# A 31-tap depthwise convolution on TensorE: from diagonal weights and VectorE taps to replicated taps in 32-column tiles

**Trace summary.** How to read it: one execution, slowest core, us unless ns; L and a number is a source line. 1 busy time by engine, 2 the same in 40 slices (tenths; PEclk the granted TensorE clock), 3 DMA queues, 4 the chain that set the end, 5 groups by cost and what they waited for, 6 DMA issues and landing times.

```text
span 854.1 us, 11614 instructions; the slowest of 8 cores (851.1 to 854.1 us)
## 1 busy us (share of the span) xinstructions
PE 790.0 (92%) x3868; PEld 367.8 (43%) x3868; DVE 373.7 (44%) x581; ACT 233.2 (27%) x493; POOL 124.5 (15%) x159
## 2 busy tenths in 40 slices
PE   1489898987899999899999999999999999999996
PEld 1344343433444444344444444444444444444442
DVE  2967766856744545873111121344431111211332
ACT  3722122123633235552111111332221111112111
POOL 1100100000011012112333333000022222200000
PEclk9999999999799999999999999999999999999998
DMA  9862520202033325779999999511158888830111
GB/s 221 231 97 37 87 25 2 25 0 26 1 38 32 31 26 81 142 123 146 129 124 120 112 112 115 59 68 57 49 76 78 79 76 80 78 31 25 50 50 74
DMA packets 124064, 64.33 MB, mean 75 GB/s; under 512 B 113457, under 2 KB 113457, under 8 KB 124006
## 3 DMA queue, kind: packets, MB, share of 16 engines
q0 software_dynamic: 118880, 44.57, 47.1%
q1 hardware_dynamic: 5126, 19.02, 6.6%
HBM read 91.37 MB, written 8.39 MB: 117 GB/s over the span
## 4 chain that ended last, share of the span: by engine, by line
PE 82%; DVE 8%; issue 4%; ACT 3%; DMA 3%; SPq 0%; DVEq 0%; ACTq 0%
PE bank L348 50%; PE bank L665 18%; PE bank L477 7%; PE bank L632 5%; DVE sb_acc L467 3%; DMA sb_y<-x 3%; PE bank L399 1%; DVE sb_diag L422 1%; PE bank L309 1%; DVE sb_xnT L312 1%; DVE sb_xn L301 1%; PE bank L513 0%; DVE sb_h L605 0%; ACT sb_zsq L505 0%; ACT sb_tmpA L446 0%
## 5 line engine op out<-in xcount | busy, mean ns | idle before, releaser
L348 PE MATMUL bank<-sb_xn2T,sb_wr 128*128 128x512 bf16 x1408 | 304.2, 379 | 0.0
L348 PEld LDWEIGHTS bank<-sb_xn2T,sb_wr 128*128 128x128 bf16 x1408 | 137.7, 98 | 165.9
L688 DVE TENSOR_TENSOR sb_actb<-bank,sb_sring 128x512 bf16<-128x512 f32 x88 | 60.9, 691 | 237.0 <-PE bank L348 233.8
L665 PE MATMUL bank<-sb_w_down,sb_actb 128*128 128x512 bf16 x704 | 153.4, 379 | 0.0
L348 PE MATMUL bank<-sb_xnT,sb_wr 128*128 128x512 bf16 (+1 forms) x768 | 147.1, 346 | 0.0
L686 ACT ACTIVATE sb_sring<-bank 128x512 f32<-128x512 f32 x88 | 52.5, 597 | 243.3 <-PE bank L348 243.3
L665 PEld LDWEIGHTS bank<-sb_w_down,sb_actb 128*128 128x128 bf16 x704 | 68.5, 98 | 81.5 <-issue 0.3
L348 PEld LDWEIGHTS bank<-sb_xnT,sb_wr 128*128 128x128 bf16 x768 | 66.1, 98 | 76.1 <-issue 1.5
L477 PE MATMUL bank<-sb_g_bf,sb_diag 128*128 128x512 bf16 x384 | 88.4, 389 | 8.9 <-ACT sb_g_bf L451 8.9
L467 DVE SCALAR_TENSOR_TENSOR sb_acc<-sb_g,sb_parT,sb_acc 128x512 f32<-128x512 f32 x96 | 72.1, 751 | 25.2 <-ACT sb_acc L463 16.2
L216 POOL DMA_DIRECT2D sb_wr<-w_gate x44 | 38.5, 875 | 250.2 <-PE bank L348 241.4
(11 more groups left out here) (80 smaller groups left out, 482.4 us busy)
## 6 DMA issues: line engine op xcount, KB each, us to landing
sb_wr<-w_gate POOLq DMA_DIRECT2D x44, 256.0 KB, 5.8
sb_wr<-w_up POOLq DMA_DIRECT2D x44, 256.0 KB, 5.8
sb_y<-x SPq DMA_DIRECT2D x8, 1024.0 KB, 9.5
sb_h<-x POOLq DMA_DIRECT2D x16, 512.0 KB, 5.5
out<-sb_h SPq DMA_DIRECT2D x16, 512.0 KB, 2.6
sb_w_down<-w_down POOLq DMA_DIRECT2D x22, 256.0 KB, 6.2
sb_wr<-w_in POOLq DMA_DIRECT2D x20, 256.0 KB, 5.7
sb_w_out<-w_out POOLq DMA_DIRECT2D x4, 512.0 KB, 5.4
```

Source lines behind the costliest of these rows:

```text
L348: fns = [(lambda e, k=k: e.matmul(banks[b][:, 0:ncol], wring[slot][:, k, :], act_T[:, k, col0:col0 + ncol], start=(k == 0), stop=(k == KD ...
L665: fns = [(lambda e, f=f, b=b, dh=dh: e.matmul(banks[b][:, :], actb[:, f, j * 128:(j + 1) * 128], w_down[:, f, dh * 512:(dh + 1) * 512], st ...
L688: P.op("dve", lambda e, bu=bu, sr=sr, f=f, t2=t2: e.tensor_tensor(out=actb[:, f, t2 * 512:(t2 + 1) * 512], in0=banks[bu][:, :], in1=sring[ ...
```

**Old kernel.**

| | before |
|---|---|
| median of 2 runs | 857.17 us (856.14 to 858.2) |
| profiled execution, time | 855.68 us |
| its slowest core, span | 854.1 us |
| spans of the 8 cores | 851.1 to 854.1 us |
| PE busy | 790.0 us (92%) |
| DVE busy | 373.7 us (44%) |
| ACT busy | 233.2 us (27%) |

**Task.**

```python
def mixer(xn, w_in, conv_a_w, conv_b_w, conv_b_bias, ln_b_gain, ln_b_bias, w_out):
    h = jnp.einsum("btd,de->bte", xn, w_in)
    b_gate, c_gate, h_a, glu_val, glu_gate = jnp.split(
        h, [W_A, 2 * W_A, 3 * W_A, 3 * W_A + W_B], axis=-1)
    y_a = b_gate * causal_depthwise_conv(c_gate * h_a, conv_a_w)
    g = glu_val * jax.nn.sigmoid(glu_gate)
    z = causal_depthwise_conv(g, conv_b_w) + conv_b_bias.astype(g.dtype)
    y_b = jax.nn.silu(layer_norm(z, ln_b_gain, ln_b_bias))
    y = jnp.concatenate([y_a, y_b], axis=-1)
    return jnp.einsum("bte,ed->btd", y, w_out)
...
def reference(...):
    ...
        mix = mixer(rms_norm(h, pre_mix_norm[l]), ...)
        h = h + rms_norm(mix, post_mix_norm[l])
        ff = swiglu(rms_norm(h, pre_ffn_norm[l]), w_gate[l], w_up[l], w_down[l])
        h = h + rms_norm(ff, post_ffn_norm[l])
    return h[:, N_META:, :]
```

**Patch.**

`g` is written straight to bfloat16. For each of the four sub-blocks of 32 channels, four copies of its rows, each shifted by one time step more, are stacked on the 128 partitions of `grep` by DMAs from SBUF to SBUF, 16 per channel block. A matmul then contracts over 32 channels times 4 taps into 32 output channels; 8 of them cover 32 taps (the last weight is zero), and the four sub-blocks stand at four column positions of the array. All taps are on TensorE, and ScalarE adds the bias as it empties the bank. The projections of block cc+1 are issued ahead of the convolution of block cc, and its copies behind it. In the diff below, "..." stands for lines of the old path B that are removed and for unchanged lines. The tap weights also come in as a rearranged array `wrep`.

```diff
+    wrep_d = din("wrep", [128, 4 * 32])
...
-    g_bf = [sb(m1, "g_bf%d" % i, [128, GOFF + S], BF16, R) for i in range(2)]
-    diag2 = [sb(m1, "diag%d" % i, [128, 25, 128], BF16, R) for i in range(2)]
+    GW = GOFF + S + 2
+    g_bf = [sb(m1, "g_bf%d" % i, [128, GW], BF16, R) for i in range(2)]
+    WG = S + 28
+    grep = sb(m1, "grep", [128, 4, GW], BF16, R)
+    Wall = [sb(m1, "Wall%d" % i, [128, 32, 32], BF16, R) for i in range(2)]
+    wrep_sb = sb(m1, "wrep_sb", [128, 4, 32], F32, R)
+    Jt = sb(m1, "Jt", [128, 64], F32, R)
+    Jb = sb(m1, "Jb", [128, 32], BF16, R)
...
     acc = [sb(m1, "acc_%d" % i, [128, 512], F32, R) for i in range(2)]
...
+
+    P.dma("sp", lambda e: e.dma_start(out=wrep_sb[:, :, :].rearrange("p c k -> p (c k)"), in_=wrep_d), "setup_wrep",
+          w=["wrep"])
+    P.op("dve", lambda e: e.tensor_tensor(out=Jt[:, 0:32], in0=ident_f[:, 0:32], in1=ident_f[:, 32:64], op=ALU.add),
+         r=["ident_f"], w=["Jt0"])
+    P.op("dve", lambda e: e.tensor_tensor(out=Jt[:, 32:64], in0=ident_f[:, 64:96], in1=ident_f[:, 96:128], op=ALU.add),
+         r=["ident_f"], w=["Jt1"])
+    P.op("dve", lambda e: e.tensor_tensor(out=Jb[:, :], in0=Jt[:, 0:32], in1=Jt[:, 32:64], op=ALU.add),
+         r=["Jt0", "Jt1"], w=["Jb"])
+
+    def B_glu(cc):
         sv, sg_ = next_chunk(), next_chunk()
         gs = cc % 2
...
         bv = proj(sv, xnT, ("xnT", "m"), 0, NMETA)
         bg = proj(sg_, xnT, ("xnT", "m"), 0, NMETA)
         a = nextA()
         P.op("act", lambda e, bg=bg, a=a: e.activation(out=tmpA[a][:, 0:NMETA], in_=banks[bg][:, 0:NMETA], func=AF.Sigmoid),
              r=[("bank", bg)], w=[("tmpA", a)])
...
+        P.op("dve", lambda e, bv=bv, a=a: e.tensor_tensor(out=g_bf[gs][:, 30:GOFF], in0=banks[bv][:, 0:NMETA],
                                                        in1=tmpA[a][:, 0:NMETA], op=ALU.mult),
...
+             r=[("bank", bv), ("tmpA", a)], w=[("g", gs, "m")])
+        for tg in range(NG):
             col0 = NMETA + tg * 512
             bv = proj(sv, xnT, ("xnT", tg), col0, 512)
             bg = proj(sg_, xnT, ("xnT", tg), col0, 512)
             a = nextA()
...
             P.op("act", lambda e, bg=bg, a=a: e.activation(out=tmpA[a][:, :], in_=banks[bg][:, :], func=AF.Sigmoid),
                  r=[("bank", bg)], w=[("tmpA", a)])
...
+            P.op("dve", lambda e, bv=bv, a=a, tg=tg: e.tensor_tensor(
+                out=g_bf[gs][:, GOFF + tg * 512:GOFF + (tg + 1) * 512], in0=banks[bv][:, :], in1=tmpA[a][:, :], op=ALU.mult),
+                r=[("bank", bv), ("tmpA", a)], w=[("g", gs, tg)])
+
+    def B_rep(cc):
+        gs = cc % 2
+        gkeys = [("g", gs, t) for t in range(NG)] + [("g", gs, "m"), ("g", gs, "z"), ("g", gs, "z2")]
+        for b in range(4):
+            for r in range(4):
+                P.dma("sp", lambda e, b=b, r=r: e.dma_start(out=grep[32 * r:32 * r + 32, b, 0:WG],
+                                                           in_=g_bf[gs][32 * b:32 * b + 32, 16 + r:16 + r + WG]),
+                      "rep", r=gkeys, w=["grep"])
+
+    def B_conv(cc):
+        wl = cc % 2
+        P.op("dve", lambda e: e.tensor_tensor(
+            out=Wall[wl][:, :, :], in0=Jb[:, :].unsqueeze(1).broadcast_to([128, 32, 32]),
+            in1=wrep_sb[:, cc, :].unsqueeze(2).broadcast_to([128, 32, 32]), op=ALU.mult),
+            r=["Jb", "wrep"], w=[("Wall", wl)])
         for tg in range(NG):
...
             bz = bank()
...
+            fns = [(lambda e, q=q, b=b, bz=bz, tg=tg: e.matmul(
+                banks[bz][32 * b:32 * b + 32, :], Wall[wl][:, q * 4 + b, :],
+                grep[:, b, tg * 512 + 4 * q:tg * 512 + 4 * q + 512],
+                start=(q == 0), stop=(q == 7), tile_position=(0, 32 * b))) for q in range(8) for b in range(4)]
+            P.group("pe", fns, r=[("Wall", wl), "grep"], w=[("bank", bz)])
+            P.op("act", lambda e, bz=bz, tg=tg: e.activation(
+                out=zb[:, cc, tg * 512:(tg + 1) * 512].bitcast(F32R), in_=banks[bz][:, :], func=AF.Identity,
+                bias=parT[:, cc, 34:35]),
+                r=[("bank", bz), "parT"], w=[("zb", cc, tg)], extra=fence_x)
...
+    _dv = grep[:, :, :].rearrange("p b j -> p (b j)").bitcast(F32)
     _gv = [g[:, :].bitcast(F32) for g in g_bf]
-    mean_v = [_dv[t // 2][:, (t % 2) * 512:(t % 2 + 1) * 512] for t in range(NG)]
+    mean_v = [_dv[:, t * 512:(t + 1) * 512] for t in range(NG)]
...
-        path_B(cc)
+        if cc == 0:
+            B_glu(0)
+            B_rep(0)
+        if cc + 1 < 4:
+            B_glu(cc + 1)
+        B_conv(cc)
+        if cc + 1 < 4:
+            B_rep(cc + 1)
...
+    wb32 = np.concatenate([f32(inputs["conv_b_w"]).reshape(31, WA), np.zeros((1, WA), np.float32)], axis=0)
+    wrep = np.ascontiguousarray(wb32.reshape(8, 4, 4, 4, 32).transpose(1, 4, 2, 0, 3)).reshape(128, 128)
```

More of the change, by code:

```diff
@@ L280, in build_nc @@
         P.op("pool", lambda e, i=i: e.memset(g_bf[i][:, 0:30], 0.0), w=[("g", i, "z")])
+        P.op("pool", lambda e, i=i: e.memset(g_bf[i][:, GOFF + S:GW], 0.0), w=[("g", i, "z2")])
     P.op("dve", lambda e: e.tensor_copy(ident_b[:, :], ident_f[:, :]), r=["ident_f"], w=["ident_b"])
@@ L409, in path_A @@
             ln_advance(NG + a_iter[0])
-    NPE = 24
-    g32 = [sb(m1, "g32_%d" % i, [128, 30 + 512], F32, R) for i in range(2)]
     acc = [sb(m1, "acc_%d" % i, [128, 512], F32, R) for i in range(2)]
-    gm32 = sb(m1, "gm32", [128, NMETA], F32, R)
-    n32 = [0]
-    def path_B(cc):
+    P.dma("sp", lambda e: e.dma_start(out=wrep_sb[:, :, :].rearrange("p c k -> p (c k)"), in_=wrep_d), "setup_wrep",
[7 more added lines that the diff above has]
+    def B_glu(cc):
         sv, sg_ = next_chunk(), next_chunk()
         gs = cc % 2
[L420 to L425, removed]
         bv = proj(sv, xnT, ("xnT", "m"), 0, NMETA)
@@ L430, in path_B @@
              r=[("bank", bg)], w=[("tmpA", a)])
-        P.op("dve", lambda e, bv=bv, a=a: e.tensor_tensor(out=gm32[:, :], in0=banks[bv][:, 0:NMETA],
+        P.op("dve", lambda e, bv=bv, a=a: e.tensor_tensor(out=g_bf[gs][:, 30:GOFF], in0=banks[bv][:, 0:NMETA],
                                                        in1=tmpA[a][:, 0:NMETA], op=ALU.mult),
[L433 to L438, removed]
+             r=[("bank", bv), ("tmpA", a)], w=[("g", gs, "m")])
+        for tg in range(NG):
             col0 = NMETA + tg * 512
@@ L442, in glu @@
             a = nextA()
-            cur = n32[0] % 2
-            n32[0] += 1
-            slots[tg] = cur
             P.op("act", lambda e, bg=bg, a=a: e.activation(out=tmpA[a][:, :], in_=banks[bg][:, :], func=AF.Sigmoid),
                  r=[("bank", bg)], w=[("tmpA", a)])
-            P.op("dve", lambda e, bv=bv, a=a, cur=cur: e.tensor_tensor(
-                out=g32[cur][:, 30:542], in0=banks[bv][:, :], in1=tmpA[a][:, :], op=ALU.mult),
-                r=[("bank", bv), ("tmpA", a)], w=[("g32", cur)])
@@ L451, in glu @@
[L451 to L470, removed]
@@ L472, in path_B @@
-        glu(0)
+            P.op("dve", lambda e, bv=bv, a=a, tg=tg: e.tensor_tensor(
[9 more added lines that the diff above has]
+                      "rep", r=gkeys, w=["grep"])
@@ L473, in path_B @@
+    def B_conv(cc):
[4 more added lines that the diff above has]
+            r=["Jb", "wrep"], w=[("Wall", wl)])
         for tg in range(NG):
-            if tg + 1 < NG:
-                glu(tg + 1)
             bz = bank()
-            fns = [(lambda e, k=k, bz=bz, tg=tg: e.matmul(
-                banks[bz][:, :], diag[:, k, :], g_bf[gs][:, 16 + tg * 512 + k:16 + tg * 512 + k + 512],
-                start=(k == 0), stop=(k == NPE - 1))) for k in range(NPE)]
@@ L480, in path_B @@
[L480 to L487, removed]
@@ L489, in build_nc @@
-    _dv = [d[:, :, :].rearrange("p k e -> p (k e)").bitcast(F32) for d in diag2]
+            fns = [(lambda e, q=q, b=b, bz=bz, tg=tg: e.matmul(
[7 more added lines that the diff above has]
+                r=[("bank", bz), "parT"], w=[("zb", cc, tg)], extra=fence_x)
@@ L721 @@
                           f32(inputs["ln_b_bias"]).reshape(1, WA)], axis=0)
-    shared = dict(meta=meta, gains=np.ascontiguousarray(gains), par=np.ascontiguousarray(par),
+    wb32 = np.concatenate([f32(inputs["conv_b_w"]).reshape(31, WA), np.zeros((1, WA), np.float32)], axis=0)
+    wrep = np.ascontiguousarray(wb32.reshape(8, 4, 4, 4, 32).transpose(1, 4, 2, 0, 3)).reshape(128, 128)
+    shared = dict(meta=meta, gains=np.ascontiguousarray(gains), par=np.ascontiguousarray(par), wrep=wrep,
                   w_in=f32(inputs["w_in"]).reshape(D, EIN), w_out=f32(inputs["w_out"]).reshape(D, D),
```

**Predicted.** TensorE was the limit from 55 to 209 us; now convolutions wait for copies. First projections 15 us plus 4 × (32 + 14) give 199 against 154, 45 more, less most of a 5.57 us wait: 895 us, range 868 to 945.

**Effect.** Change in run time: +8.5%.

The kernel with the change takes 929.4 us (median of 11 runs) against 856.84 us (median of 10): 8.5% slower, ratio 1.0852, 95% interval 1.0829 to 1.0875. One of these 11 runs and one of the four of the last experiment fell into a slower state, with a lower granted clock on the cores of one die (1004.37 and 965.7 us); without them the medians are 929.33 and 915.3 us.

A forecast was written before the change was run, and what follows sets the result against it.

The forecast's parts named there:

- Serial copies: Ahead of each convolution, 16 copies of 128 KB into grep, each waiting for the last: 2.0 us each, 32 a block.
- the part of a landing that is not transfer: In a 512 KB store landing in 2.6 us, some 1.2 us; used to estimate 1.55 us for a 128 KB copy.
- issue and wake-up: On each copy into grep, 0.33 us of issue and the wake-up on top of 1.55 us, making 2.0 us.
- The convolution on 32-column tiles: On TensorE, a block's convolution falls from 21 us to some 9, or 18 at half clock; 14 in the sum.
- The statistics of the layer norm: The 5.57 us wait ahead of the statistics mostly goes.
- The path that had to stay exposed: Copies start only after the preceding convolution; 15 us of projections hide beneath them, the convolution cannot.
- The clock: TensorE idles long, so its clock is likely low when each convolution starts.
- the doubling, from 9 us to 18: A block's convolution takes some 9 us at full clock and some 18 at half the clock.
- the factor of three: Four 32-column tiles on TensorE overlap by about three, so a block's convolution falls from 21 us to some 9.
- The rival that the tiles would not overlap at all: A block's convolution takes 28 us at full clock, 55 at half: 950 us or more; no separate chance given.

The follow-up runs named there:

- the last experiment: The kernel with the change, with the w_out load held until the last convolution has been emptied: 915.3 us, ratio 1.0678 to the kernel before.

**Why the prediction was right.**

**The main cause.** The forecast was 895 us, range 868 to 945; the kernel takes 929.4. The change made TensorE wait for 16 copies per channel block, and the scheduler's single key for the tile `grep` made each copy wait until the one before had landed. With a key and a semaphore of its own for each copy, and nothing else changed, the kernel takes 822.9 us in place of 929.4, and is 4% faster than the one before (856.8). With twice as many copies of half the size it takes 1036.2 us. The loss is a chain of landings, and not bytes, the DMA rate or the new matmuls.

**Serial copies, forecast at 2.0 us each and 32 us a block: right in mechanism, too low in size.** Undisturbed, a copy is released every 2.33 us, and the last block's 16 took 37.8 us. The forecast took 1.2 us as the part of a landing that is not transfer, from output stores that land in 2.6 us; for these copies it is about 1.6 us: a copy of half the bytes still takes 1.95 us and a whole one 2.27, where 1.55 was forecast. The 2.0 us came as near as it did because the forecast added 0.45 us of issue and wake-up to each landing: the 2.27 us already begin with the issue, and the next copy follows 0.06 us behind (2.33 − 2.27). The Trainium skill, "DMA: Bandwidth & Descriptors", section "Anatomy of one DMA — SWDGE (gpsimd) path", gives a fixed cost near 2 us per DMA, most of it the wait for the write to be confirmed. The trace agrees that a large part is fixed, with 1.6 us, for another path (the SP queue, SBUF to SBUF); what fills that part no run here shows.

**What the forecast left out: landings beside weight loads.** The four blocks' copies took 57.4, 40.0, 40.5 and 37.8 us, 175.7 in all, where 64 × 2.33 us would be 149. The 27 us between are landings of 3.6 to 7.7 us while weight loads are under way. About half of it is the load of the output projection's weights: when that was held until the last convolution had ended, the first block's copies took 44.2 us in place of 57.4, and the time fell to 915.3 us. The other half, beside the loads of the input projection's weights, was not tried by itself. Merely moving the output projection's load in the program by two blocks gave 930.2 us, since it then met the second block's copies.

**The convolution on 32-column tiles, forecast at 14 us a block: better than that.** It took 8.5 to 9.7 us in place of some 21. The four blocks' sum was 36.9 us against 56 forecast, 19 us less. The two errors have opposite signs: 175.7 − 128 = 48 us more for the copies, 19 less for the matmuls, net 29 of the 34 us between the forecast of 895 and 929. Of the 48 us, 21 are the size of a landing and 27 the collisions that the forecast left out. It is in part luck, then, that the time came as near as it did: with the copies' error alone it would have been 943, at the range's edge of 945.

**The statistics of the layer norm.** The forecast let a wait of 5.57 us ahead of them mostly go. A wait of 2.89 us stayed, and the stretch from the end of path B to path A became only 1.9 us shorter (22.4 us before, 20.5 after). That is most of the 5 us that are left of the 34.

**The path that had to stay exposed.** The forecast had the projections of the next block hide beneath the copies and the convolution outside of them. The trace shows just that: 14.4 us of projections run from 133 to 147.4 us within a block's 40 us of copies, and TensorE then waits 25.7 us. For the last block there is nothing to hide, and the wait is 37.9 us.

**The clock.** It was forecast to be low when each convolution starts. Two views of PE by windows show it, the first inside the wait of the second block, the other from the start of its convolution; PEclk is the granted clock as a share of full speed:

```profile
core 5: us, PE busy (x), PEclk, DMA share, GB/s
147.50:150.00 2.50, 0.00 (x0) 1.00 1.09 105
150.00:155.00 5.00, 0.00 (x0) 0.71 0.78 106
155.00:160.00 5.00, 0.00 (x0) 0.50 0.23 53
```

```profile
core 5: us, PE busy (x), PEclk, DMA share, GB/s
173.10:174.50 1.40, 1.40 (x16) 0.50 0.00 0
174.50:176.00 1.50, 1.50 (x20) 0.51 0.00 0
176.00:177.50 1.50, 1.50 (x32) 1.00 0.04 11
```

With no matmul running, the clock is granted in full until 150 us, at 0.71 on average from 150 to 155 us, and at 0.50, the lower level of 1.2 GHz, behind that. The convolution's first 2.9 us run at 0.50 with 16 to 20 matmuls in a window, and from 176 us at full clock with 32 (a matmul that reaches over an edge counts in both windows). At half speed these 2.9 us hold the work of 1.45, so by this estimate the low clock costs this convolution about 1.5 us, and not the doubling, from 9 us to 18, that the forecast allowed for. At 7.0 us each at full clock, an estimate from the same convolution's mean clock of 0.83 (8.48 × 0.83), the four would take 28 us: of the 19 us that they came out below the forecast, 8 are overlap better than the factor of three (9 us a block) and 11 a low clock that cost less. The rival that the tiles would not overlap at all, 950 us or more, did not come about.

**What to carry to other kernels.**

Before a chain of small DMAs is added, read who writes which key: transfers into disjoint parts of a tile under one key become a chain of landings, and here the last block's copies took 37.8 us in a chain and 11.9 without it, for the same bytes. Price such a chain by the landing time of a DMA of that kind, and not by its bytes. A load that collides with such a chain has to be held until the chain is over; moving it in the program may only move the collision (930.2 us when moved, 915.3 when held).

**What was not expected of the hardware.**

- Four 32-column matmuls overlap almost completely. A convolution that starts at the low clock took 8.48 us at a mean granted clock of 0.83; by estimate (8.48 × 0.83) that is about 7.0 us at full clock, or 55 ns for each of 128 matmuls, where a 128-column matmul of the same 512 columns took 216 ns (5.19 us for 24): 3.9 times. The Trainium skill, "TensorE: Matmul & The Clock Gate", section "Measured speedup vs the span model", lists 2.38 times for three column tiles. Four of them here, in a stream of 128 matmuls, come nearer to the ideal than that.
- A copy of 129.8 KB lands in 2.27 us although its bytes move in 0.7 us, and a single one beside weight loads took up to 7.74 us.
